# A two-layer encoder with 384 row gathers: a limit on the gathers in flight, and the halo's value products moved in the attention

## The chip, the cores and the metric

The kernel runs on the eight cores of one Trainium2 chip, each with 64 of the 512 tokens. The cores exchange nothing. The metric is device microseconds of the slowest core, as the median of several executions. Names: PE is TensorE, DVE VectorE, ACT ScalarE, POOL GpSimd, SP SyncE (it only issues transfers here).

## The reference, cut to what matters

Two layers. Each is a token mixer with a residual, then a retrieval layer with a residual. The mixer of layer 0 is a gated MLP over chunks, that of layer 1 sliding-window attention with sinks. A token of a 64-token chunk attends to its own chunk and the one before (the halo), so each core computes layer 0 for its own 64 tokens and for 64 halo tokens, and layer 1 for its own alone.

```python
def peer_layer(h, w_query, keys_1, keys_2, expert_u, expert_v):
    ...
    idx = jnp.take_along_axis(cand_i, pos, axis=-1)      # (tokens, 8 heads, 16 experts)
    gate = jax.nn.softmax(top_s, axis=-1)
    ...
        u_sel = expert_u[ic]
        a = jax.nn.gelu(jnp.einsum('td,thkd->thk', xc, u_sel)) * gc
        v_sel = expert_v[ic]
        return jnp.einsum('thk,thkd->td', a, v_sel)
```

Every token picks 128 of 16384 experts, and each expert has a u row and a v row of 1024 float32 numbers. In the attention, `scores = q k^T`, a softmax with a sink, `out = p v`, then the product with `w_o`.

## The kernel before, in words

**Gathers.** An indirect DMA of POOL brings one expert row for each of 128 partitions: 128 x 4 KB = 524 KB. A round is 16 gathers of u and 16 of v. Layer 0 has eight rounds (four heads on two partition halves, for own and halo tokens): 128 u and 128 v gathers. Layer 1 has four rounds: 64 and 64. u rows go to a ring of eight buffers (U_RING), v rows to one of 14 (V_RINGS). Every ring slot has a semaphore of its own, `u_loaded0` to `u_loaded7` and `v_loaded0` to `v_loaded13`, to which a landed gather adds 16.

**Order on POOL.** `gathers(layer)` writes out the order of the issues. In layer 0 the 128 u gathers go with the 64 v gathers of the own tokens between them (v number v after u number 4 + 2v), and then the 64 v gathers of the halo alone; the rotation tables of the attention are worked out after v number 70. In layer 1, v number v goes after u number v + 8, so that u and v alternate and eight v gathers end the layer. A u gather waits for the product of the u row eight before (`dot_done`, DVE), a v gather for the addition of the v row 14 before (`row_added`, PE), and the first u gather of each half round for its experts (`expert_ready`, DVE).

**Who uses the rows.** DVE multiplies each landed u row with the token and sums (L1012, 1.22 us), and routes the next round in between. ACT and DVE make weights from these dots, four at a time, and ACT a diagonal block for each v row (L669). PE adds a v row with two column halves of a matmul with that diagonal (L1422, helper `add_rows`), in order of v. In layer 0, `own_attention(v)` puts pieces of the attention of the own tokens between the v rows.

**Between the layers.** When the 128th v row of layer 0 is added, DVE copies the halo's sum (L1084), and `attention()` on PE, DVE and ACT runs the halo part: transposes of the halo tokens, key product (L1511), value product (`keys_or_values`, L1431, eight matmuls into `accs[1]`), normalisation and rotation of the keys on DVE (up to L1099), transpose of the turned keys (L1517), scores of the halo keys (`scored(1)`, L1498), then by head group r = 0, 1: maximum (L1104), exponentials on ACT (L712), division (L1117), transpose (L1523), copy (L718). Then the value products (L1530), their copies on ACT (L722), the W_o product (L1539), the residual (L1121), and queries and routing of layer 1, before its first gather can go.

**SP.** It loads the weights in 2 MB chunks. The last six (W_o, and the queries of layer 1) wait for `row_added0` 124 and 126, for `q_proj` and, the last of them, for `kv_mm` 4, that is for the halo's value product; then comes the gain of layer 1.

The gathers are issued in `gather_u` (L472) and `gather_v` (L482).

## Time and profile before

| | |
|---|---|
| runs | 867.16 us median of 3 (865.47 to 867.61) |
| profiled execution | 868.93 us |
| its span on the slowest core, 6 | 867.2 us (the cores: 853.4 to 867.2) |
| busy, share of the span | PE 63%, DVE 57%, POOL 50%, ACT 25% |
| DMA | 270.63 MB, mean 312 GB/s |
| q0, the gathers | 202.76 MB, 70.9% of 16 engines' span |
| q1, SP's loads | 67.36 MB, 23.5% |

The span runs from the first to the last instruction of core 6; the time of the execution has what lies around it as well. In the views below, a stretch gives the busy time of PE, PEld (weight load), DVE, ACT and POOL with the number of instructions that fall in it, then the clock granted to TensorE (1.00 is 2.4 GHz, 0.50 is 1.2 GHz), the mean busy share of the 16 DMA engines and their GB/s. A line of the order of time gives the start, the length, engine, source line, operation, what is written and read, how many instructions are merged, and in brackets how long the engine was idle before and what ended that. Issues of transfers (SPq) aren't counted as busy.

### The profile page before, as it was taken

To read this page: it belongs to the slowest core of one execution; us is meant where nothing else is said; L and a number is where in the kernel's file an instruction comes from. 1 tells how busy PE (TensorE), PEld (TensorE's weight loads), DVE (VectorE), ACT (ScalarE), POOL (GpSimd) and SP (SyncE) were. 2 spreads that over 40 slices of the span, in tenths; PEclk is the share of its full clock that TensorE was granted. 3 is DMA by queue.
4 is the path that set the end of the run, shared out by engine and by line. 5 is a ranking of instruction groups with operands and counts; after the bars stand their busy time and mean duration, and the time that the engine had idled before them with its cause. 6 is when DMAs were issued, how large, how long until landed. Compare 5 with 4: busy or idle time off the path is not lost.

```text
span 867.2 us, 8232 instructions; the slowest of 8 cores (853.4 to 867.2 us)
## 1 busy us (share of the span) xinstructions
PE 549.5 (63%) x2855; PEld 219.8 (25%) x2855; DVE 492.4 (57%) x1107; ACT 220.8 (25%) x463; POOL 430.6 (50%) x447
## 2 busy tenths in 40 slices
PE   4999999946574344444433489868783356656556
PEld 1456975423231010100000033312341111101001
DVE  3857999476495776868674410110356666564332
ACT  4655974222111201120120042220330302102010
POOL 6316700074587565656565766550016667555540
PEclk9799999886895555555555589999796675555558
DMA  9999789999999999999999999996969999999992
GB/s 270 339 334 317 245 288 326 334 326 309 321 306 318 327 327 326 322 332 326 327 331 330 324 333 326 320 323 239 321 231 315 354 326 329 333 316 336 326 348 99
DMA packets 62228, 270.63 MB, mean 312 GB/s; under 512 B 7364, under 2 KB 7748, under 8 KB 58348
## 3 DMA queue, kind: packets, MB, share of 16 engines
q0 software_dynamic: 55824, 202.76, 70.9%
q1 hardware_dynamic: 6364, 67.36, 23.5%
q8 instruction: 23, 0.38, 0.2%
q14 instruction: 17, 0.14, 0.0%
HBM read 269.83 MB, written 0.26 MB: 311 GB/s over the span
## 4 chain that ended last, share of the span: by engine, by line
DMA 38%; DVE 13%; POOL 9%; issue 6%; PE 4%; ACT 1%; another core or an unknown queue 1%; DVEq 0%; POOLq 0%; ACTq 0%
DMA arena<-in_u_table,arena 20%; DMA arena<-in_v_table,arena 11%; DVE arena L1012 7%; DMA raw<-in_v_table,arena 6%; POOL arena L472 4%; POOL raw L482 3%; POOL arena L482 2%; PE acc L1422 1%; PE bank L1539 1%; DVE junk L954 1%; DVE routing L955 1%; DVE routing L947 0%; PE pair L1340 0%; PE acc L1431 0%
## 5 line engine op out<-in xcount | busy, mean ns | idle before, releaser
L472 POOL DMA_INDIRECT arena<-in_u_table,arena x192 | 189.1, 985 | 269.8 <-DVE arena L956 131.7
L1422 PE MATMUL acc<-raw,arena 128*64 128x512 f32 x424 | 160.7, 842 | 121.5 <-DMA raw<-in_v_table,arena 90.5
L1012 DVE SCALAR_TENSOR_TENSOR arena<-arena,mid 128x1024 f32<-128x1024 f32 x128 | 155.4, 1218 | 108.5 <-DMA arena<-in_u_table,arena 70.5
L1422 PE MATMUL acc<-arena 128*64 128x512 f32 x344 | 131.6, 857 | 103.9 <-DMA arena<-in_v_table,arena 64.3
L482 POOL DMA_INDIRECT raw<-in_v_table,arena x106 | 102.7, 969 | 45.4 <-issue 30.1
L679 ACT ACTIVATE arena<-arena 128x4 f32<-128x4 f32 x48 | 9.9, 205 | 368.6 <-DVE arena L1012 262.1
L482 POOL DMA_INDIRECT arena<-in_v_table,arena x86 | 82.3, 956 | 40.6 <-issue 21.5
L746 DVE TENSOR_TENSOR wsp<-raw,wsp 128x2048 bf16<-128x2048 f32 x36 | 88.3, 2488 | 18.7 <-ACT wsp L513 18.7
L1422 PEld LDWEIGHTS acc<-raw,arena 128*64 128x64 f32 x424 | 32.7, 171 | 238.5 <-issue 207.7
L1012 DVE SCALAR_TENSOR_TENSOR arena<-arena,pair 128x1024 f32<-128x1024 f32 x48 | 58.4, 1217 | 35.3 <-DMA arena<-in_u_table,arena 30.6
L1422 PEld LDWEIGHTS acc<-arena 128*64 128x64 f32 x344 | 25.3, 173 | 199.2 <-issue 180.1
L513 ACT CAST wsp<-raw 128x2048 bf16<-128x2048 f32 x34 | 62.9, 1897 | 38.6 <-PE pair L1215 20.3
L669 ACT ACTIVATE arena<-twin,arena 128x64 f32<-128x64 f32 x192 | 53.9, 338 | 64.6 <-PE acc L1422 46.9
L1345 PE MATMUL pair<-ident,arena 128*128 128x128 f32 x24 | 6.2, 349 | 59.9 <-issue 45.2
L1340 PE MATMUL pair<-raw,arena 128*64 128x256 f32 x320 | 42.2, 423 | 1.2 <-issue 0.8
L1197 PE MATMUL mid<-wsp,arena 128*128 128x512 bf16 x144 | 38.6, 427 | 3.9 <-ACT wsp L521 3.3
L1229 PE MATMUL bank<-arena,wsp 128*128 128x128 bf16 x576 | 33.0, 219 | 0.2 <-DVE wsp L746 0.2
L1229 PEld LDWEIGHTS bank<-arena,wsp 128*128 128x128 bf16 x576 | 32.4, 98 | 0.5 <-issue 0.3
L1264 PE MATMUL acc<-wsp,arena 128*128 128x512 bf16 x144 | 32.1, 379 | 0.3 <-DVE arena L806 0.3
L1340 PEld LDWEIGHTS pair<-raw,arena 128*64 128x64 f32 x320 | 25.2, 154 | 19.1 <-issue 10.6
L1024 DVE SCALAR_TENSOR_TENSOR arena<-arena,routing 128x4 f32<-128x4 f32 x48 | 10.7, 223 | 27.6 <-ACT arena L679 19.6
L1084 DVE COPY arena<-acc 128x512 f32<-128x512 f32 x1 | 0.7, 692 | 37.1 <-PE acc L1422 37.1
(273 smaller groups left out, 623.7 us busy)
## 6 DMA issues: line engine op xcount, KB each, us to landing
raw<-in_stream SPq DMA_DIRECT2D x25, 2048.0 KB, 11.9
wsp<-in_stream SPq DMA_DIRECT2D x5, 2048.0 KB, 24.6
arena<-in_u_table,arena POOLq DMA_INDIRECT x192
raw<-in_stream SPq DMA_DIRECT2D x4, 512.0 KB, 11.2
raw<-in_v_table,arena POOLq DMA_INDIRECT x106
arena<-in_v_table,arena POOLq DMA_INDIRECT x86
xres<-in_x_main SPq DMA_DIRECT2D x1, 512.0 KB, 4.6
arena<-in_mix_main POOLq DMA_DIRECT2D x1, 512.0 KB, 13.6
```

Source lines behind the costliest of these rows:

```text
L472: pool.indirect_dma_start(u_rows[g % U_RING], None, u_tables[layer], bass.IndirectOffsetOnAxis(ap=expert[:, r, k:k + 1], axis=0)) \
L482: pool.indirect_dma_start(v_row(layer, v), None, v_tables[layer], bass.IndirectOffsetOnAxis(ap=expert[:, r, k:k + 1], axis=0)) \
L513: nc.scalar.copy(parts(c)[0][:, at], raw[c % RAW][:, at]).then_inc(hi_done, 1)
L669: nc.scalar.activation(diag[v % DIAGS], twin[:, 0:OWN], ACT.Copy, scale=dots[:, r, k:k + 1]).then_inc(sem("diag_ready" + n), 1)
L746: nc.vector.tensor_tensor(parts(c)[1][:, at], raw[c % RAW][:, at], parts(c)[0][:, at], ALU.subtract).then_inc(lo_done, 1)
L1012: nc.vector.scalar_tensor_tensor(u_rows[g % U_RING], u_rows[g % U_RING], 1.0, x_, ALU.mult, ALU.mult, accum_out=dots[:, r, k:k + 1]).then_ ...
L1024: nc.vector.scalar_tensor_tensor(dots[:, r, at], dots[:, r, at], grec[:, r:r + 1], gates[:, r, at], ALU.mult, ALU.mult).then_inc(sem("weig ...
L1197: mm = nc.tensor.matmul(bank, hT[a_][:, k, :], w[b][:, k, :], start=i == 0 and k == 0, stop=False)
L1229: mm = nc.tensor.matmul(bank[:, at], w[b][:, k, at], hT[a_][:, k, :], start=k == 0 and i == 0, stop=k == KT - 1 and i == 2)
L1264: mm = nc.tensor.matmul(accs[half], y_T[c % 2][a_][:, f, :], w[b][:, f, 512 * half:512 * half + 512], start=c == 0 and f == 0 and i == 0, ...
L1340: mm = nc.tensor.matmul(bank[OWN * z:OWN * z + OWN, 0:256], x_, w[:, k, 256 * z:256 * z + 256], start=k == 0, stop=k == KT - 1)
L1422: mm = nc.tensor.matmul(acc_[OWN * half:OWN * half + OWN, :], diag[v % DIAGS], v_row(layer, v)[:, 512 * half:512 * half + 512], start=laye ...
```

## The change

Three edits. (1) Ahead of every gather POOL also waits until an earlier gather has landed, so that at most max(3, (left + 1) // 2) are in flight, where left counts the gathers of this layer that are not out yet. (2) On PE the halo's value product goes from behind the key product to behind `scored(1)`, and DVE takes its result after the division of both head groups and no longer before. (3) The four value products go by head group first: both halves z of group 0 after `prob_T` 1, then both of group 1 after `prob_T` 2; `pv_mm` rises after each matmul of group 1.

```diff
@@ -266,6 +266,12 @@
         def value_due(v):
 
             return WEIGHED + 2 * v
+
+        U_BEFORE = ROUNDS[0] * TOPK // U_RING
+
+        def flights(left):
+
+            return max(3, (left + 1) // 2)
 
         def group_of(r):
 
@@ -463,12 +469,21 @@
             def gathers(layer):
                 n, rounds = f"{layer}", ROUNDS[layer]
 
+                landed = []
+
+                def in_flight():
+                    at = len(landed) - flights(2 * TOPK * rounds - len(landed))
+                    if at >= 0:
+                        pool.wait_ge(landed[at][0], landed[at][1])
+
                 def gather_u(r, k):
                     g = r * TOPK + k
                     if k % PIECE == 0:
                         pool.wait_ge(sem("expert_ready" + n), g // PIECE + 1)
                     if g >= U_RING:
                         pool.wait_ge(sem("dot_done" + n), g - U_RING + 1)
+                    in_flight()
+                    landed.append((sem(f"u_loaded{g % U_RING}"), 16 * (U_BEFORE * layer + g // U_RING + 1)))
                     pool.indirect_dma_start(u_rows[g % U_RING], None, u_tables[layer],
                                             bass.IndirectOffsetOnAxis(ap=expert[:, r, k:k + 1], axis=0)) \
                         .then_inc(sem(f"u_loaded{g % U_RING}"), 16)
@@ -479,6 +494,8 @@
                         pool.wait_ge(sem("row_added" + n), v - V_RINGS + 1)
                     elif layer == 0 and v in (V_RING, V_RING + 4):
                         pool.wait_ge(sem("q_mm"), 4 if v == V_RING else 6)
+                    in_flight()
+                    landed.append((sem(f"v_loaded{v % V_RINGS}"), 16 * (v_before(layer, v) + v // V_RINGS + 1)))
                     pool.indirect_dma_start(v_row(layer, v), None, v_tables[layer],
                                             bass.IndirectOffsetOnAxis(ap=expert[:, r, k:k + 1], axis=0)) \
                         .then_inc(sem(f"v_loaded{v % V_RINGS}"), 16)
@@ -1001,7 +1018,7 @@
                         x_ = gain_b[:, :] if r == HALO_TURNS[0] else pair[:, :]
                     for k in range(TOPK):
                         g = r * TOPK + k
-                        before = (ROUNDS[0] * TOPK // U_RING) * layer
+                        before = U_BEFORE * layer
                         if layer == 0 and g == 0:
                             dve.wait_ge(sem("mid_ready"), 2)
                         elif layer == 0 and g == HALO_AT:
@@ -1105,10 +1122,6 @@
                     link(nc.vector.scalar_tensor_tensor(smax[:, at], smax[:, at], HD ** -0.5, sink[:, at], ALU.mult, ALU.max))
                     nc.vector.tensor_tensor(esink[:, at], sink[:, at], smax[:, at], ALU.subtract)
                     nc.vector.tensor_scalar(nmax[:, at], smax[:, at], -1.0, None, ALU.mult).then_inc(sem("max_ready"), 1)
-                dve.wait_ge(sem("kv_mm"), 4)
-                halo = slice(OWN, P)
-                nc.vector.scalar_tensor_tensor(qkv[halo, 768:1024], accs[1][halo, 0:256], rstd[halo, 7:8], bqkv[halo, 768:1024],
-                                               ALU.mult, ALU.add).then_inc(sem("qkv_ready"), 1)
                 for r in range(2):
                     at = slice(4 * r, 4 * r + 4)
                     dve.wait_ge(sem("prob_exp"), r + 1)
@@ -1117,6 +1130,10 @@
                     nc.vector.tensor_tensor(prob[:, r, :, :], prob[:, r, :, :],
                                             srec[:, at].unsqueeze(2).broadcast_to([P, 4, P]), ALU.mult) \
                         .then_inc(sem("prob_ready"), 1)
+                dve.wait_ge(sem("kv_mm"), 4)
+                halo = slice(OWN, P)
+                nc.vector.scalar_tensor_tensor(qkv[halo, 768:1024], accs[1][halo, 0:256], rstd[halo, 7:8], bqkv[halo, 768:1024],
+                                               ALU.mult, ALU.add).then_inc(sem("qkv_ready"), 1)
                 dve.wait_ge(sem("wo_mm"), 1)
                 nc.vector.tensor_tensor(x2c, x1c, pb[7][:, :], ALU.add).then_inc(sem("x2_ready"), 1)
 
@@ -1511,25 +1528,25 @@
                         mm = nc.tensor.matmul(pb[6][OWN * z:OWN * z + OWN, 0:2 * HD], x_[:, k % 4, k // 4, :],
                                               kv[:, k, 2 * HD * z:2 * HD * z + 2 * HD], start=k == 0, stop=k == KT - 1)
                 mm.then_inc(sem("kv_mm"), 1)
-                keys_or_values(accs[1][OWN:P, 0:256], x_, kv, KT)
-
                 pe.wait_ge(sem("turned"), 2)
                 nc.tensor.transpose(pb[5][:, 0:P], halo_turned, ident[:, :]).then_inc(sem("k_tr"), 1)
                 pe.wait_ge(sem("k_T"), 2)
                 scored(1).then_inc(sem("qk_mm"), 1)
+                keys_or_values(accs[1][OWN:P, 0:256], x_, kv, KT)
                 for r in range(2):
                     pe.wait_ge(sem("prob_ready"), r + 1)
                     for b in range(4):
                         mm = nc.tensor.transpose(pb[4 + r][:, P * b:P * b + P], prob[:, r, b, :], ident[:, :])
                     mm.then_inc(sem("prob_tr"), 1)
                 pe.wait_ge(sem("qkv_ready"), 5)
-                pe.wait_ge(sem("prob_T"), 2)
-                for z, bank in enumerate((pb[6], mids[0])):
-                    for r in range(2):
+                for r in range(2):
+                    pe.wait_ge(sem("prob_T"), r + 1)
+                    for z, bank in enumerate((pb[6], mids[0])):
                         at = HD * SLOTS + 256 + HD * (2 * z + r)
                         mm = nc.tensor.matmul(bank[HD * r:HD * r + HD, 0:256], qkv[:, at:at + HD],
                                               prob_T[:, r, :, OWN * z:OWN * z + OWN], start=True, stop=True)
-                    mm.then_inc(sem("pv_mm"), 1)
+                        if r == 1:
+                            mm.then_inc(sem("pv_mm"), 1)
                 for i in range(2):
                     wait_direct(D_WO + i)
                 for k in range(KT):
```

## Rows read from the trace of the kernel before

**Rows 1.** The page's slices, DMA line: mean busy share in tenths
```profile
DMA  9999789999999999999999999996969999999992
```

**Rows 2.** Cores: span and mean granted clock
```profile
core 6: 867.2 us, clock 0.721
```

**Rows 3.** Chain that ended last (page): shares of the span by line
```profile
DMA arena<-in_u_table,arena 20%; DMA arena<-in_v_table,arena 11%; DVE arena L1012 7%; DMA raw<-in_v_table,arena 6%; POOL arena L472 4%; POOL raw L482 3%; POOL arena L482 2%; PE acc L1422 1%; PE bank L1539 1%; DVE junk L954 1%; DVE routing L955 1%; DVE routing L947 0%; PE pair L1340 0%; PE acc L1431 0%
```

**Rows 4.** Stretches, core 6: length, busy us by engine, clock, DMA share, GB/s
```profile
780.00:843.00 63.00, 35.55 (x72) 5.82 (x72) 24.49 (x47) 9.29 (x29) 33.96 (x36) 0.50 0.99 335
843.00:849.00 6.00, 3.55 (x8) 0.65 (x8) 2.14 (x3) 0.00 (x0) 0.00 (x0) 0.59 0.84 341
849.00:855.00 6.00, 3.74 (x16) 0.91 (x16) 1.77 (x5) 1.27 (x5) 0.00 (x0) 1.00 0.25 98
855.00:861.00 6.00, 5.09 (x22) 1.14 (x20) 0.00 (x0) 0.00 (x0) 0.00 (x0) 1.00 0.08 31
```

**Rows 5.** Stretches of core 6 at the end of layer 0
```profile
588.00:592.00 4.00, 4.00 (x48) 1.27 (x44) 0.00 (x0) 0.00 (x0) 0.00 (x0) 1.00 0.89 334
592.00:600.00 8.00, 6.10 (x22) 1.84 (x20) 0.00 (x0) 0.00 (x0) 0.00 (x0) 0.79 0.35 140
```

**Rows 6.** Order of time, core 6, end of layer 1: start us, us, engine
```profile
834.40 0.94 POOL L482 DMA_INDIRECT raw<-in_v_table,arena  x1 [0.30 <-issue]
...
835.65 0.94 POOL L482 DMA_INDIRECT raw<-in_v_table,arena  x1 [0.30 <-issue]
...
860.80 1.08 PE L1422 MATMUL acc<-raw,arena 128*64 128x512 f32 x4 [0.17 <-DMA raw<-in_v_table,arena]
...
862.03 1.08 PE L1422 MATMUL acc<-raw,arena 128*64 128x512 f32 x4 [0.16 <-DMA raw<-in_v_table,arena]
```

**Rows 7.** Order of time, core 6, end of layer 0
```profile
599.73 3.56 SPq L367 DMA_DIRECT2D raw<-in_stream  x4
...
602.65 1.08 PE L1422 MATMUL acc<-arena 128*64 128x512 f32 x4 [0.18 <-DMA arena<-in_v_table,arena]
```

**Rows 8.** Order of time, first gather of layer 1: cores 6, 4, 0
```profile
645.46 0.94 POOL L472 DMA_INDIRECT arena<-in_u_table,arena  x1 [61.21 <-DVE arena L956]
...
651.98 1.22 DVE L1012 SCALAR_TENSOR_TENSOR arena<-arena,mid 128x1024 f32<-128x1024 f32 x1 [1.97 <-DMA arena<-in_u_table,arena]
...
643.30 0.94 POOL L472 DMA_INDIRECT arena<-in_u_table,arena  x1 [59.58 <-DVE arena L956]
...
648.57 1.22 DVE L1012 SCALAR_TENSOR_TENSOR arena<-arena,mid 128x1024 f32<-128x1024 f32 x1 [0.71 <-DMA arena<-in_u_table,arena]
...
636.71 0.94 POOL L472 DMA_INDIRECT arena<-in_u_table,arena  x1 [61.21 <-DVE arena L956]
...
641.30 1.22 DVE L1012 SCALAR_TENSOR_TENSOR arena<-arena,mid 128x1024 f32<-128x1024 f32 x1
```

**Rows 9.** Stretch of core 7 while core 6 is almost idle
```profile
646.00:651.00 5.00, 0.00 (x0) 0.00 (x0) 3.57 (x14) 0.21 (x1) 3.92 (x5) 0.50 1.01 403
```

**Rows 10.** Order of time, core 6, attention between the layers
```profile
607.83 3.62 PE L1431 MATMUL acc<-wsp,arena 128*64 128x256 f32 x16
...
610.26 0.29 DVE L1099 TENSOR_TENSOR arena<-arena 128x128 f32<-128x128 f32 x1
...
611.37 0.33 PE L1517 MATMUL pair<-ident,arena 128*128 128x128 f32 x1
...
615.08 0.49 DVE L1110 SCALAR_TENSOR_TENSOR wsp<-acc,small,wide 64x256 f32<-64x256 f32 x1
...
616.81 1.11 PE L1523 MATMUL pair<-ident,arena 128*128 128x128 f32 x4 [4.05 <-DVE arena L1117]
...
620.17 1.12 PE L1530 MATMUL bank<-arena,wsp 128*64 128x256 f32 x4 [0.77 <-ACT arena L718]
...
621.91 9.14 PE L1539 MATMUL bank<-raw,arena 128*64 128x512 f32 x32
```

**Rows 11.** Stretch of core 6 in attention
```profile
616.00:620.00 4.00, 2.23 (x8) 1.43 (x8) 1.75 (x5) 2.25 (x9) 0.00 (x0) 0.50 0.95 303
```

## The prediction, made before the changed kernel ran

> **What bounds the kernel now.** I read the page's DMA line first, then the cores, the chain that ended last, the stretches at the two places where the gathers run out, and the attention between the layers. The DMA engines are nine tenths busy or more in all but five of forty slices, and the last slice, at two tenths, is the emptiest [rows 1]. Core 6 is the slowest [rows 2], and on its chain 37% of the span is waiting for u and v rows to land [rows 3]. So the gathers set the pace, and what can be won lies where the DMA engines are not all at work.
>
> That is so in two places. On core 6 the DMA engines work at 335 GB/s with share 0.99 from 780 to 843 us. Then nothing more is issued, the last gather having gone out at 835.65 [rows 6], and the share falls to 0.84, 0.25 and 0.08 in three stretches of 6 us [rows 4]. A share of 0.08 is little more than one engine of sixteen. The engines have drifted apart: the fast ones are through their queue while one still has many gathers before it, and a row can't be used until all sixteen parts are there. The last rows arrive 862.03 - 860.80 = 1.23 us apart [rows 6]. This is close to what PE itself needs for a row; as DMA is named for both idle times, I take landings to set it. The same at the end of layer 0: share 0.89 for 4 us, then 0.35 for 8 us [rows 5], and the last row starts at 602.65 [rows 7].
>
> **What stands in the two tails.** From 843 to 861 the engines moved 6 x (341 + 98 + 31) = 2820 KB [rows 4]. At 335 GB/s this is 8.4 us, and it took 18: at most **9.6 us** to be had. From 588 to 600 they moved 4 x 334 + 8 x 140 = 2456 KB [rows 5], 7.3 us of work in 12; with the 2.65 us up to 602.65 [rows 7], of which I count 2.6, at most **7.3 us**.
>
> **Part 1, the limit.** In the code, a gather that goes out with L left (itself included) waits until the one that lies max(3, (L+1)//2) back has landed. In layer 1 the ring of eight u rows allows some 16 in flight, so the new wait is the stricter one for the last 30 gathers; in layer 0 the 14 v rows allow 14, and it binds for the last 26. Before these it waits for what landed long ago. Each wait is one more instruction on POOL's queue. Gathers issued back to back are 835.65 - 834.40 = 1.25 us apart [rows 6], with 0.30 us between them, while the stretch before moved one gather of 524 KB in 524/335 = 1.56 us [rows 4]. So POOL has 0.31 us to spare for each, and I price the instruction at nothing; without that cover it would be some hundredths of a us each. Behind a waiting gather stand only later gathers (the rotation tables of layer 0 are queued before the limit binds), and PE waits for their landings.
>
> The gain: a fast engine that is held back leaves bandwidth to the slow one, which then does a gather in about 1.25 us and not 1.56. But the limit can hold an engine only once its own lead exceeds what is allowed, and the allowance shrinks by one for every two gathers. It takes away the lead late, and while it does, held engines idle as they did before. Bounds are none of the 9.6 and 7.3 us, and all of them. I take half, since a schedule that begins at 16 and ends at 3 leaves a mean of about half the drift standing: **-4.8** and **-3.7 us**. This is the softest number of the sum.
>
> The price: with three in flight, three gathers need one turn-round, from POOL's issue to the landing being seen. The trace has it where the queue was empty, at the first gather of layer 1. Core 6: 651.98 - 645.46 = 6.5 us; core 4: 648.57 - 643.30 = 5.3; core 0: at most 641.30 - 636.71 = 4.6, since there DVE came later than the row [rows 8]. I take the middle one, 5.3, because in the tail the neighbour that shares the memory (rows 9 show such a pair) is neither idle nor at full rate. That is 1.77 us for a gather against 1.25. Three in flight hold for the last six gathers: 6 x (1.77 - 1.25) = **+3.1 us** for each layer. The two gathers with four in flight need 1.33 and cost 0.2, left out. Bounds: at 4.6 us 6 x 0.28 = 1.7; at 6.5 us 6 x 0.92 = 5.5. So layer 1 gives -4.8 + 3.1 = -1.7 and layer 0 -3.7 + 3.1 = -0.6.
>
> The Trainium skill (DMA: Bandwidth & Descriptors, Anatomy of one DMA) puts such a transfer at about 2.0 us plus the bytes over 436 GB/s. By it, an estimate, the turn-round would be 3.2 us, three in flight would still give 1.07 us for a gather, the floor would cost nothing and the sum would be 6.2 us lower. Every row of rows 8 that times a landing is above that, so I keep the rows.
>
> At the end of layer 0 SP sends the first W_o chunk once row 123 is added (599.73 [rows 7]). With the last four gathers further apart its packets now share the engines with two of them. Nothing if it starts late enough, at most about one gather's time, 1.3 us; I count 0 and keep 1.3 for the range.
>
> **Part 2, the halo's values behind the scores.** The eight value matmuls (16 records, 3.62 us from 607.83) stand ahead of the transpose of the turned keys. DVE had these keys at 610.26 + 0.29 = 610.55, and PE took them at 611.37 [rows 10]. Behind the scores the transpose can start some 0.1 us after DVE: **-0.7 us** for everything that follows. The values then run from about 612.0 to 615.7, where PE only waited for the softmax; its first transposes would now start at 616.81 - 0.7 = 616.1. So the values are hidden with 0.4 us to spare. DVE's 0.49 us of L1110 [rows 10] goes behind both probability products and lies beside PE's second transposes. SP's load of D_Q1+2, which waits for the values, goes out some 4 us later; the DMA engines are full of earlier chunks then (share 0.95 [rows 11]), so this costs nothing. If that cover were gone it would cost up to those 4 us.
>
> **Part 3, value products by head group.** From the start of the products (620.17) to the first W_o matmul (621.91) are 1.7 us [rows 10]. Two of the four matmuls now go ahead, after the first copy, and only one stands between the second copy and attn_T: half of 1.12 us, so **-0.5 us**. The wait for qkv_ready 5 stands ahead of both groups, but L1110 is over before the transposes of the second group are.
>
> **Sum:** -1.7 - 0.6 - 0.7 - 0.5 = -3.5 us. The profiled execution took 868.93 us around its span of 867.2, and would come to 865.4. The median of the runs shown is 1.77 us lower, so 867.16 - 3.5, rounded: **863.7 us**.
>
> **Rivals.**
> *A, the forecast:* the tails shorten by more than the floor costs. 863.7, chance 0.50.
> *B, floor and recovery cancel.* For: while core 6 was idle, from 646 on, core 7 ran at 403 GB/s [rows 9], not 335. So what one core leaves its neighbour, its mate, takes, and an engine held on core 6 may speed core 7 rather than core 6's slow engine. Then a third of 16.9 us comes back, 5.6, against 6.2 for the floors, and the 1.2 us of attention stand: 867.16 + 6.2 - 5.6 - 1.2 = 866.6. The Trainium skill (HBM Reference, Specifications) says that the two cores of a pair share one domain's bandwidth and that one alone gets well above its half; rows 9 agree. Against: both mates' tails overlap. Chance 0.25.
> *C, slower: three in flight starve the queue.* The place is the last six gathers of each layer, the price 5.5 us for each at a turn-round of 6.5 us (core 6 of rows 8), and a quarter of 16.9 us comes back, since a short queue idles every engine: 11.0 - 4.2 - 1.2 = +5.6, 872.8. It decides once 12 x (t/3 - 1.25) is above the 8.5 + 1.2 us that A has, from t = 6.2 us. Against: two of three cores of rows 8 are below that. Chance 0.18.
> *D, the clock in attention.* PE now stands almost idle from 608 to 612 while it waits for the turned keys, and the granted clock may fall to 1.2 GHz under the values; it fell to 0.50 after the idle time ahead of 616.81 before [rows 10, 11]. The values would take 7.2 us and delay the transposes by 3.6 - 0.4 = 3.2 us: -0.3 in all, 866.9. On the other side the clock may hold under W_o, whose 9.14 us began at half clock, and give 2 us. Chance of the bad half 0.07.
> That the change does not do what it says would need landings that are seen before the waits are reached; 16 in flight against 3 rules it out.
>
> **How the numbers follow.** A measurement of this kernel can tell 0.3%, 2.6 us. Faster by more: A and a little of D's good side, 0.52. Within: B and D, 0.30. Slower: C, 0.18. The range runs from A with three quarters recovered and a turn-round of 4.6 us (-12.7 + 3.4 - 1.2 = -10.5, of which I cut the last part as unlikely) to C's near half: 857.5 to 870.5. A's own range is 858 to 865.
>
> **What would show it.** In the stretches before the last landing the share stays above 0.5 until some 5 us before the end, and no stretch of 6 us is near 0.08; the last six issues of POOL are about 1.8 us apart, and last issue to last landing falls from 26 us to about 6. Near 2.2 us apart is C. The transpose of the turned keys follows DVE within 0.2 us. If shares are level and the end has still not moved, B is right. The forecast is wrong if the layer 0 tail or the final tail grows.

## The result, and the profile after

The changed kernel takes **893.25 us** (median of 4, 884.61 to 904.86) against 866.81 of the kernel before beside it: ratio **1.0273, 95% interval 1.0185 to 1.0362**. Run once more beside three experiments it took 888.12 against 871.10, ratio 1.0186 (1.0148 to 1.0223). So the forecast, 863.7 and faster, missed in size and in sign. The ratio leaves out one of the four executions, the profiled one, in which cores 0 and 1 ran at a lower clock and 14 us or more above the others; what follows is read on core 6, which was not disturbed, as before.

The cores and core 6's forty slices, against [rows 1, 2]:

```profile
core 1: 903.1 us, clock 0.707
core 6: 870.4 us, clock 0.725
```

```profile
DMA  9999889999999999999999999999819999999995
```

The last slice has risen from two tenths to five: the limit did fill the end of layer 1. Now the place where the time went. The order of time of core 6 at the end of layer 0, against [rows 7] (L499 is `gather_v`, L1439 `add_rows`, L373 SP's chunks, L1101 the copy of the halo's sum, L1084 before):

```profile
584.69 0.94 POOL L499 DMA_INDIRECT raw<-in_v_table,arena  x1 [1.75 <-DMA raw<-in_v_table,arena]
...
588.22 0.94 POOL L499 DMA_INDIRECT arena<-in_v_table,arena  x1 [0.80 <-DMA raw<-in_v_table,arena]
588.78 6.29 SPq L373 DMA_DIRECT2D raw<-in_stream  x4
...
591.45 2.28 PE L1439 MATMUL acc<-raw,arena 128*64 128x512 f32 x8 [2.77 <-DMA raw<-in_v_table,arena]
592.07 0.94 POOL L499 DMA_INDIRECT arena<-in_v_table,arena  x1 [2.91 <-DMA raw<-in_v_table,arena]
...
600.57 1.98 PE L1439 MATMUL acc<-arena 128*64 128x512 f32 x4 [6.84 <-DMA arena<-in_v_table,arena]
...
608.38 1.98 PE L1439 MATMUL acc<-arena 128*64 128x512 f32 x4 [5.84 <-DMA arena<-in_v_table,arena]
610.40 0.69 DVE L1101 COPY arena<-acc 128x512 f32<-128x512 f32 x1 [48.75 <-PE acc L1439]
```

The first of SP's 2 MB chunks goes out at 588.78, 0.56 us after the last gather but one and 3.3 us ahead of the last; three more follow within the 6.29 us of its line. The rows of these last two gathers are used 12.4 and 16.3 us after their issue. Before, the chunks went out at 599.73, when every gather had been out for over 15 us and PE was at the last rows [rows 7]. The stretches, against [rows 5]:

```profile
588.00:592.00 4.00, 1.23 (x8) 0.23 (x4) 0.00 (x0) 0.00 (x0) 0.94 (x1) 1.00 1.02 310
592.00:596.00 4.00, 1.60 (x8) 0.23 (x4) 0.00 (x0) 0.00 (x0) 0.94 (x1) 1.00 0.97 384
596.00:600.00 4.00, 0.00 (x0) 0.00 (x0) 0.00 (x0) 0.00 (x0) 0.00 (x0) 0.57 0.99 332
600.00:604.00 4.00, 1.98 (x4) 0.32 (x4) 0.00 (x0) 0.00 (x0) 0.00 (x0) 0.50 0.99 319
604.00:608.00 4.00, 0.00 (x0) 0.00 (x0) 0.00 (x0) 0.00 (x0) 0.00 (x0) 0.50 1.01 367
...
612.00:616.00 4.00, 3.38 (x32) 3.29 (x32) 0.82 (x3) 0.26 (x1) 0.00 (x0) 0.50 0.97 324
```

The engines are full and PE is idle: a busy share near 1.00 says nothing of whose bytes are moved. The DMA view of the stretch 592 to 600 us (queue, records, MB, share) says it:

```profile
q1 hardware_dynamic: 154, 2.26, 72.9%
q0 software_dynamic: 163, 0.60, 24.9%
```

About as many records of SP's queue (q1) as of the gathers (q0), but 2.26 MB/154 = 14.7 KB each against 0.60/163 = 3.7 KB. So the engines serve the two queues in near-equal numbers of rows, and a row of a chunk is 16 KB, a row of a gather 4 KB. The gathers get 0.60/2.86 = 21% of the bytes. From 600 to 608 us, with one gather left, it is 156 records against 127, and 16% of the bytes. At a fifth of 335 GB/s a gather of 524 KB takes 7.8 us, and the last two rows are 608.38 - 600.57 = 7.81 us apart. The Trainium skill (DMA: Bandwidth & Descriptors, Queues, rings and completion order) says that each engine goes round its queues packet by packet; the near-equal counts agree with that. Whether the queues alternate row by row or in groups of rows, the counts don't tell.

The granted clock fell to 0.50 while PE stood idle and was still there from 612 to 616, so the attention began at half clock. Its key product took 3.68 us, against 1.97 in attn_only below, on the same core:

```profile
613.11 3.68 PE L1528 MATMUL bank<-wsp,arena 128*64 128x128 f32 x32 [0.62 <-DVE arena L880]
```

At the end of layer 1, the last six issues of core 6 and the last rows, against [rows 6]:

```profile
848.18 0.94 POOL L499 DMA_INDIRECT arena<-in_v_table,arena  x1 [1.65 <-DMA raw<-in_v_table,arena]
...
856.58 0.94 POOL L499 DMA_INDIRECT arena<-in_v_table,arena  x1 [3.01 <-DMA arena<-in_v_table,arena]
...
859.08 0.95 POOL L499 DMA_INDIRECT raw<-in_v_table,arena  x1 [0.30 <-issue]
...
862.61 3.76 PE L1439 MATMUL acc<-raw,arena 128*64 128x512 f32 x8 [0.18 <-DMA raw<-in_v_table,arena]
866.41 0.69 DVE L1156 TENSOR_TENSOR xres<-xres,acc 128x512 f32<-128x512 f32 x1 [18.57 <-PE acc L1439]
```

and its stretches, against [rows 4]:

```profile
849.00:855.00 6.00, 3.64 (x14) 0.68 (x12) 0.00 (x0) 0.00 (x0) 2.00 (x3) 0.99 0.76 238
855.00:861.00 6.00, 2.16 (x8) 0.45 (x8) 0.00 (x0) 0.00 (x0) 2.83 (x3) 1.00 0.65 213
861.00:867.00 6.00, 4.84 (x12) 0.78 (x12) 0.58 (x1) 0.00 (x0) 0.00 (x0) 0.72 0.36 143
```

From last issue to last addition are 866.41 - 859.08 = 7.3 us, where the prediction expected a fall from 26 to about 6: the limit did what it says. But the issues are (859.08 - 848.18)/5 = 2.2 us apart, the mark that the prediction set for rival C, and the share is 0.76 and 0.65 and not full.

### The profile page after: what moved, and what is told of

It reads as the page before. It is cut to its first block, busy times and chain, and to the rows that moved or that the text cites. A ratio compares the mean times of both kernels' runs of the same rounds, so it can differ in the third digit from the quotient of the medians.

```text
span 903.1 us, 8475 instructions; the slowest of 8 cores (866.6 to 903.1 us)
## 1 busy us (share of the span) xinstructions
PE 568.4 (63%) x2855; PEld 237.7 (26%) x2855; DVE 487.3 (54%) x1107; ACT 221.2 (24%) x463; POOL 420.5 (47%) x447
## 4 chain that ended last, share of the span: by engine, by line
DMA 25%; PE 9%; issue 8%; DVE 6%; POOL 3%; another core or an unknown queue 2%; ACT 1%; POOLq 0%; DVEq 0%; ACTq 0%
DMA raw<-in_v_table,arena 12%; DMA arena<-in_v_table,arena 9%; PE acc L1439 5%; DMA arena<-in_u_table,arena 4%; DVE arena L1029 3%; POOL arena L487 1%; POOL arena L499 1%; PE bank L1556 1%; POOL raw L499 1%; PE acc L1448 1%; PE bank L1528 0%; PE pair L1357 0%; PE pair L1332 0%; DVE routing L972 0%
## 5 line engine op out<-in xcount | busy, mean ns | idle before, releaser
L487 POOL DMA_INDIRECT arena<-in_u_table,arena x192 | 186.4, 971 | 298.0 <-DVE arena L973 145.6
L1439 PE MATMUL acc<-raw,arena 128*64 128x512 f32 x424 | 162.5, 836 | 128.0 <-DMA raw<-in_v_table,arena 84.1
L1439 PE MATMUL acc<-arena 128*64 128x512 f32 x344 | 130.8, 836 | 105.1 <-DMA arena<-in_v_table,arena 68.9
L499 POOL DMA_INDIRECT raw<-in_v_table,arena x106 | 103.1, 972 | 63.9 <-issue 26.4
L499 POOL DMA_INDIRECT arena<-in_v_table,arena x86 | 82.1, 955 | 50.2 <-issue 23.4
L763 DVE TENSOR_TENSOR wsp<-raw,wsp 128x2048 bf16<-128x2048 f32 x36 | 84.5, 2379 | 31.0 <-ACT wsp L530 30.9
L1439 PEld LDWEIGHTS acc<-raw,arena 128*64 128x64 f32 x424 | 35.0, 172 | 243.5 <-issue 199.7
L1439 PEld LDWEIGHTS acc<-arena 128*64 128x64 f32 x344 | 28.5, 173 | 193.5 <-issue 184.4
L1214 PE MATMUL mid<-wsp,arena 128*128 128x512 bf16 x144 | 42.9, 463 | 4.1 <-ACT wsp L538 2.6
L1281 PE MATMUL acc<-wsp,arena 128*128 128x512 bf16 x144 | 38.5, 436 | 0.0
L1246 PE MATMUL bank<-arena,wsp 128*128 128x128 bf16 x576 | 38.5, 239 | 0.0
L1246 PEld LDWEIGHTS bank<-arena,wsp 128*128 128x128 bf16 x576 | 38.0, 108 | 0.2
L1101 DVE COPY arena<-acc 128x512 f32<-128x512 f32 x1 | 0.7, 691 | 44.8 <-PE acc L1439 44.8
```

The source lines that it names most:

```text
L487: pool.indirect_dma_start(u_rows[g % U_RING], None, u_tables[layer], bass.IndirectOffsetOnAxis(ap=expert[:, r, k:k + 1], axis=0)) \
L499: pool.indirect_dma_start(v_row(layer, v), None, v_tables[layer], bass.IndirectOffsetOnAxis(ap=expert[:, r, k:k + 1], axis=0)) \
L763: nc.vector.tensor_tensor(parts(c)[1][:, at], raw[c % RAW][:, at], parts(c)[0][:, at], ALU.subtract).then_inc(lo_done, 1)
L1214: mm = nc.tensor.matmul(bank, hT[a_][:, k, :], w[b][:, k, :], start=i == 0 and k == 0, stop=False)
L1246: mm = nc.tensor.matmul(bank[:, at], w[b][:, k, at], hT[a_][:, k, :], start=k == 0 and i == 0, stop=k == KT - 1 and i == 2)
L1281: mm = nc.tensor.matmul(accs[half], y_T[c % 2][a_][:, f, :], w[b][:, f, 512 * half:512 * half + 512], start=c == 0 and f == 0 and i == 0, ...
```

## The experiments

Each run is compared with the kernel before on its own chip. In the first column the floor is the least number of gathers that the limit allows in flight, and SP's gate the number of rows of layer 0 that must be added before SP sends its first W_o chunk (124 where none is given); runs with the same letter ran on the same chip. Three phases are read off every core's order of time; the table has the median of the eight cores. **Tail 0**: from the issue of the 27th gather from the end of layer 0, just ahead of those for which the limit binds, to the copy of the halo's sum. **Attention**: from that copy to the residual. **Tail 1**: from the issue of the 32nd gather from the end of layer 1 to the final addition.

| kernel (floor, SP's gate) | chip | ratio (95%) | tail 0 | attention | tail 1 |
|---|---|---|---|---|---|
| before | | 1 | 61.0 | 26.1 | 73.9 |
| the change (3, 124) | | 1.0273 (1.0185 to 1.0362) | 75.1 | 25.8 | 74.5 |
| attn_only: no limit | a | 0.9971 (0.9956 to 0.9986) | 60.9 | 23.8 | 73.5 |
| limit_l1: layer 1 only | a | 1.0012 (0.9995 to 1.0030) | 61.7 | 23.6 | 75.2 |
| limit_l0: layer 0 only | a | 1.0167 (1.0140 to 1.0195) | 77.2 | 25.9 | 72.0 |
| sp_after_128 (3, 128) | a | 1.0014 (0.9999 to 1.0028) | 62.7 | 24.2 | 76.0 |
| sp_4k (3, 124) | b | 1.0116 (1.0083 to 1.0148) | 67.4 | 25.9 | 74.7 |
| chunks_early: no limit, 112 | b | 1.0129 (1.0102 to 1.0156) | 73.0 | 23.6 | 73.6 |
| l1_floor6: layer 1 only, 6 | b | 0.9948 (0.9929 to 0.9967) | 62.2 | 23.6 | 69.1 |
| floor6_after_128 (6, 128) | b | 0.9926 (0.9902 to 0.9950) | 59.6 | 23.9 | 69.8 |
| change_again (3, 124) | c | 1.0186 (1.0148 to 1.0223) | 75.9 | 26.1 | 76.2 |
| value_move_only: no limit | c | 0.9929 (0.9892 to 0.9966) | 61.7 | 23.6 | 72.5 |
| floor6_gate_124 (6, 124) | c | 0.9965 (0.9932 to 0.9998) | 59.9 | 23.8 | 67.8 |
| attn_after_128: no limit, 128 | c | 0.9965 (0.9929 to 1.0001) | 61.2 | 24.1 | 73.8 |
| attn_again | d | 0.9973 (0.9938 to 1.0007) | 62.1 | 23.6 | 74.3 |
| floor3_again (as limit_l1) | d | 0.9987 (0.9956 to 1.0017) | 62.1 | 23.6 | 76.0 |
| floor6_again (as l1_floor6) | d | 0.9939 (0.9906 to 0.9971) | 62.5 | 23.9 | 70.2 |
| both_again (as floor6_after_128) | d | 0.9922 (0.9888 to 0.9956) | 60.0 | 24.0 | 72.3 |

### Which part of the change costs

The limit is taken out, or kept in one layer (`layer > 1` is never true):

```diff
-                    if at >= 0:
+                    if at >= 0 and layer > 1:     # attn_only
+                    if at >= 0 and layer == 1:    # limit_l1
+                    if at >= 0 and layer == 0:    # limit_l0
```

**attn_only.** 

> The two attention edits without the limit on gathers. Theory 1 (the whole slowdown is the weight chunks of SP that overtake the last gathers of layer 0, which only the limit exposes): the attention shortens by 1.2 to 1.5 us, nothing else moves, ratio 0.998 to 0.999, about 865.4. Theory 2 (three gathers in flight starve the DMA queue at the end of each layer): the same, since the limit is off. Theory 3 (the moved value product drops the clock in the attention and delays it): 869 to 872.

**limit_l1.** 

> The attention edits and the limit, in layer 1 alone. Theory 1: layer 1 has no weight chunk at its end, so this is 1 to 3 us faster than the kernel before, 864 to 866, ratio 0.996 to 0.999. Theory 2: the floor of three costs some 5 us at the end of layer 1, 870 to 873, ratio above 1.003.

**limit_l0.** 

> The attention edits and the limit, in layer 0 alone. Theory 1: nearly the whole loss of the change is here, ratio 1.02 to 1.03, 884 to 893; the last two rows of layer 0 land only 10 us or more after their issue, beside the first weight chunks. Theory 2: half of the loss, ratio about 1.012, and the last gathers of layer 0 land some 5 to 7 us after their issue.

Nearly all the loss is in layer 0: limit_l0 lies 2.0% above attn_only, limit_l1 0.4%. In limit_l0 tail 0 is 16 us longer, and the attention loses the 2 us that it had gained. Neither theory gave these ratios by itself: limit_l0 (1.0167) and limit_l1 (1.0012) each lie between what the two expected, so both layers cost something. attn_only gained more than its 1.2 to 1.5 us, 2.3 in the attention.

**change_again**, the change itself beside three other runs. 

> The change itself once more, beside the other three on one chip. The limit in layer 0 alone gave +1.7% and in layer 1 alone +0.1% against the kernel before (each with the attention edits, which alone gave -0.3%); if the two act one after the other and don't feed each other, the whole is +1.7 +0.1 +0.3 = +2.1%, 885 us. If the cores that the chunks hold back drag their neighbours in layer 1 as well, it is 890 or more.

It came out at +1.9%, near the +2.1% of its parts; the parts act one after the other, and the first measurement of the change (+2.7%, its interval begins at 1.9) was at the high end. Against the row of before, the three medians add up to 14.4 us for the change, of some 24 measured, and to 17.2 for change_again, of some 16; what else the first measurement holds, no run tells.

### What in layer 0 costs: the chunks beside the last gathers

sp_after_128 is the whole change with one number of SP's altered:

```diff
-            sp.wait_ge(sem("row_added0"), TOPK * PH - 4)
+            sp.wait_ge(sem("row_added0"), TOPK * PH)
```

> The whole change, but SP starts its first W_o chunk when row 128 of layer 0 is added and not at row 124. Theory 1: the last gathers have the DMA engines to themselves, the copy of the halo's sum comes some 10 to 15 us earlier than in the changed kernel, the W_o product has its chunks in time or waits up to 2 us for them; ratio 0.994 to 1.002, 862 to 869. Theory 2: the start of SP's chunks doesn't matter, the ratio stays above 1.015.

12.4 and 13.2 us of tail 0 go (75.1 and 75.9 to 62.7) and the time is within 0.3% of before. So most of the cost in layer 0 isn't the waits on POOL by themselves, but the chunks that go out while two gathers are still to be served. The other side, the same harm without any limit, is chunks_early: no limit, and the W_o chunks 12 and 14 rows sooner.

```diff
-            sp.wait_ge(sem("row_added0"), TOPK * PH - 4)
+            sp.wait_ge(sem("row_added0"), TOPK * PH - 16)
...
-                if i == D_WO + 1:
+                if i == D_Q1:
                     sp.wait_ge(sem("row_added0"), TOPK * PH - 2)
```

> Attention edits, no limit at all, but both W_o chunks released when row 111 is added in place of 123 and 125; the others stay at 125. All gathers of layer 0 but the last one or two are out by then. Theory 1 (chunks beside gathers that are still in flight delay them, limit or not): 4 MB are 12.5 us at 335 GB/s, of which up to 7.3 lie where the engines stood idle before, so the tail of layer 0 grows by 5 to 12 us against the same kernel with the chunks at 123 and 125, and the time is 872 to 879. Rival (only a gather issued behind the chunks suffers, which needs the limit): tail and time as without the edit, about 867.

Tail 0 grew by 12 us, the upper end of what was expected; the time, 881.0 us, lies just above the 879 that closed its range, 1.3% above before. Its core 6, in order of time (of the four chunks of the first line two go out at 582, the others after 614):

```profile
582.28 32.92 SPq L373 DMA_DIRECT2D raw<-in_stream  x4
...
594.98 1.98 PE L1439 MATMUL acc<-arena 128*64 128x512 f32 x4 [7.38 <-DMA arena<-in_v_table,arena]
602.28 1.97 PE L1439 MATMUL acc<-arena 128*64 128x512 f32 x4 [0.66 <-DMA arena<-in_v_table,arena]
604.02 2.81 PE L1439 MATMUL acc<-raw,arena 128*64 128x512 f32 x8
```

and the queues from 588 to 600 us:

```profile
q1 hardware_dynamic: 211, 3.19, 75.1%
q0 software_dynamic: 213, 0.79, 23.6%
```

Again near-equal numbers of rows, with a fifth of the bytes for the gathers; once the 4 MB are in, the other rows come at their usual 1.25 us. The limit is only what brings gathers and chunks together.

sp_4k leaves gate and limit as in the change, and cuts each of the six chunks into four transfers with 4 KB rows:

```diff
-                sp.dma_start(dst[:, :], stream[NSPLIT + i]).then_inc(loaded, 16)
+                for j in range(4):
+                    at = slice(CH // 4 * j, CH // 4 * (j + 1))
+                    sp.dma_start(dst[:, at], stream[NSPLIT + i, :, at]).then_inc(loaded, 16)
...
-                pe.wait_ge(loaded, 16 * (before + 1))
+                pe.wait_ge(loaded, 16 * (before + (4 if i >= D_WO else 1)))
```

> The whole change, with SP's last six weight chunks each issued as four parts of 1024 columns, so that a row of a transfer is 4 KB, as a gather's is, and no longer 16 KB; same bytes, same buffers, same waits. Theory 1a (the chunks take the engines from the last two gathers of layer 0 because each of their turns on an engine moves four times the bytes): the last gather lands within about 8 us of its issue and not 16, the tail of layer 0 is 8 to 10 us shorter, and the time is about 872. Theory 1b (what decides is that the chunks are issued ahead of these gathers, or how many transfers stand in the queues, not the size of their rows): the tail stays at 74 us or more on undisturbed cores, and the time near 884; with sixteen transfers in place of four it may even be longer.

Queues and order of time of its core 6 (the queues from 606 to 614 us):

```profile
q0 software_dynamic: 272, 1.00, 47.1%
q1 hardware_dynamic: 364, 1.36, 45.4%
```

```profile
605.55 0.95 POOL L501 DMA_INDIRECT arena<-in_v_table,arena  x1 [0.98 <-DMA raw<-in_v_table,arena]
...
611.77 1.98 PE L1441 MATMUL acc<-arena 128*64 128x512 f32 x4 [3.83 <-DMA arena<-in_v_table,arena]
...
616.11 1.98 PE L1441 MATMUL acc<-arena 128*64 128x512 f32 x4 [2.37 <-DMA arena<-in_v_table,arena]
```

Records are now of equal size, the gathers get 42% of the bytes, and the last two rows are 4.3 us apart and not 7.8. Tail 0 falls by 8 us, as expected; the time, 880 us, stays above the 872 expected, since 5 us of tail 0 remain against sp_after_128 and the attention still starts cold. By these tails the size of the rows is over half of the harm, and that they share at all the rest. One thing isn't separated: the 16 issues are spread over 17.2 us, where the change has its four within 6.3, so the bytes also come forward later.

### The floor of three, and whether the narrowing brings anything

```diff
-            return max(3, (left + 1) // 2)
+            return max(6, (left + 1) // 2)
```

**l1_floor6**, with the limit in layer 1 alone: 

> Attention edits, limit in layer 1 alone, floor six in place of three. Theory (the 3.6 us by which the limit in layer 1 lost against the attention edits alone are the floor of three: too few in flight for a turn-round near 6 us): six in flight need 5.3/6 = 0.9 us for a gather, less than POOL's 1.25, so nothing is lost and some drift comes back: 864 to 867, and the last issue to the last landing is 10 to 13 us. Rival (the loss is the narrowing as a whole, since an engine held back on one core feeds its neighbour and not the slow engine): 869 to 871, as with the floor of three.

**floor6_after_128**, both layers and SP's gate at 128: 

> The whole change with floor six in both layers, and SP's first W_o chunk only when all 128 rows of layer 0 are added. If both causes are named rightly (chunks in layer 0, floor of three in both layers), this is 3 to 6 us below the same gate with the floor of three (870.1): 864 to 867, at or below the attention edits alone. If the later chunks cost what the shorter tail brings (the W_o product waited 1.5 us for its chunk at this gate), it is 867 to 870.

l1_floor6 came out within its range, at 865.7 us. floor6_after_128, at 862.5, is faster than expected: 0.9% below the same gate with a floor of three, where 3 to 6 us (0.3 to 0.7%) were expected, though the two ran on different chips.

To compare without a change of chip, four of these kernels ran once more side by side. **attn_again:** 

> Both attention edits and no limit, the base for the three that follow on the same chip. 0.3 to 0.5% below the kernel before, 866 to 868.

**floor3_again:** 

> Attention edits and the limit with its floor of three in layer 1 alone. Theory (three in flight are slower than what the narrowing brings back): 3 to 4 us above the attention edits alone, as on the first chip. Rival (the first comparison was noise): within 1 us of them.

**floor6_again:** 

> The same with a floor of six. Theory: 1 to 3 us below the attention edits alone and 5 below the floor of three, since the tail of layer 1 was 67 to 73 us on the first chip against 69 to 76 without a limit and 71 to 77 with three. Rival (what six shorten, the other cores take): level with the attention edits alone.

**both_again:** 

> The whole change with a floor of six in both layers and SP's first W_o chunk behind all 128 rows. Theory: a further 1 to 3 us below the floor of six in layer 1 alone, 861 to 864, the fastest of the four. Rival (the W_o product and the queries, whose chunks come later, eat it): level with the floor of six in layer 1 alone.

On chip d the intervals overlap. The floor of three lies 0.1% above no limit, where 3 to 4 us were expected, so by the times alone its rival, noise, isn't ruled out; a floor of six lies 0.3% below no limit and the whole version 0.2% below that, in the expected order. The tails say more. Tail 1 without a limit, with a floor of six and with a floor of three: 73.5, 69.1 and 75.2 on chips a and b, 74.3, 70.2 and 76.0 on d. So the narrowing brings back 4.1 to 4.4 us, and going from six to three costs 5.8 to 6.1. The last seven issues, as a median over the cores, are 1.23 us apart before, 1.75 with six and 2.24 with three. So of the step from six to three 6 x (2.24 - 1.75) = 2.9 us lie in the last six intervals, where the prediction had the price. Nearly as much lies ahead of them: from the 12th to the 7th issue from the end three takes 9.1 us and six 6.4, for there the floor of three already allows only five or four. Core 6 of l1_floor6, its end in stretches and in order of time:

```profile
842.00:848.00 6.00, 5.50 (x18) 1.26 (x16) 0.00 (x0) 0.00 (x0) 2.83 (x3) 0.70 0.99 332
848.00:854.00 6.00, 4.50 (x18) 0.91 (x16) 0.69 (x1) 0.00 (x0) 0.00 (x0) 1.00 0.48 183
```

```profile
845.51 0.95 POOL L499 DMA_INDIRECT raw<-in_v_table,arena  x1 [0.30 <-issue]
...
853.29 0.69 DVE L1156 TENSOR_TENSOR xres<-xres,acc 128x512 f32<-128x512 f32 x1 [13.13 <-PE acc L1439]
```

The share is 0.99 until 848, and 853.29 - 845.51 = 7.8 us after the last issue all is done, sooner than the 10 to 13 expected. A floor of three ends no sooner after its last issue (7.3), it only gets there later.

**floor6_gate_124**, the whole change with a floor of six and SP's gate where it was: 

> The whole change with floor six, SP's gate where it was. Theory: what does the harm is a gather issued behind the chunks. With six in flight the last gather goes out when gather 121 has landed, ahead of row 123's addition and so ahead of the chunks; only what is still under way meets them. The tail of layer 0 is then 62 to 66 us and the time 865 to 869. Rival (any gather in flight beside the chunks is held up by as much, as with the early chunks): the tail is 70 us or more and the time 874 or more.

Tail 0 is 59.9, shorter than expected: with six in flight the last gather is out before the gate opens. But on cores 1 and 2 the attention took 26.4 and 25.6, with the key product at 3.68 and 3.26 us, and on core 1 tail 0 was 65.7, so there the chunks may still have met some rows. **attn_after_128**, the gate alone: 

> Attention edits, no limit, SP's gate at 128 rows. In the kernel before row 123 is added 3 us before the last row, so the chunks meet only the end of the last landings. Theory: the gate by itself is worth no more than 0.5 us and costs the wait of the W_o product for its chunk, 1 to 2 us: 867 to 869, so that the floor of six, not the gate, is what takes the whole change with both below the attention edits alone. Rival (the chunks hurt even without a limit): 864 to 866.

Tail 0 is as without it (61.2), so the gate by itself gives nothing. The ratio lies where attn_only's does, inconclusive within its interval. The late gate has a price: in sp_after_128 the W_o product waited for its chunk.

```profile
619.58 7.13 PE L1556 MATMUL bank<-raw,arena 128*64 128x512 f32 x32 [1.48 <-DMA raw<-in_stream]
```

### The two attention edits

value_move_only has the value products in their old order and no limit. 

> No limit; the halo's value product behind the scores, the value products in their old order. Theory (most of what the attention edits gain is the clock: with the value product at 611 to 615 PE is not idle ahead of the W_o product, which then runs in 7.1 us and not 9.1): the W_o product takes 7.1 us, the attention of core 6 is 24 us and not 27.3, and the time is 867.5 or so, within 0.6 us of both edits. Rival (the order of the products carries it): W_o at 9 us and attention near 26.5.

Attention takes 23.6 us in it, as with both edits: the new order of the products is worth nothing that these runs show. With it the products begin 0.5 us sooner (14.8 us after the copy of the halo's sum and not 15.3, medians of the cores), but W_o begins no sooner (16.7 and 16.6). Core 6 of attn_only, against [rows 10] (L1528 was L1511, L1116 L1099, L1532 L1517, L1448 L1431, L1539 L1523, L1556 L1539):

```profile
605.46 1.97 PE L1528 MATMUL bank<-wsp,arena 128*64 128x128 f32 x32 [0.37 <-DVE arena L880]
...
609.70 0.29 DVE L1116 TENSOR_TENSOR arena<-arena 128x128 f32<-128x128 f32 x1
610.05 0.33 PE L1532 MATMUL pair<-ident,arena 128*128 128x128 f32 x1 [2.62 <-DVE arena L1116]
...
611.36 3.67 PE L1448 MATMUL acc<-wsp,arena 128*64 128x256 f32 x16
...
615.49 0.65 PE L1539 MATMUL pair<-ident,arena 128*128 128x128 f32 x4 [0.46 <-DVE arena L1130]
...
619.51 7.09 PE L1556 MATMUL bank<-raw,arena 128*64 128x512 f32 x32
```

```profile
616.00:620.00 4.00, 3.04 (x18) 1.62 (x18) 1.36 (x3) 1.92 (x4) 0.00 (x0) 1.00 1.08 352
```

The transpose follows DVE's result at once and, on every core, stands 7.6 - 6.8 = 0.8 us nearer to the copy. The values lie in what was an idle stretch of 4 us, and the clock stays at 1.00 (2.4 GHz) where it had fallen to 0.50 [rows 11]. The transposes take 0.65 us and not 1.11, and the W_o product 7.09 and not 9.14. On core 6 the attention falls by 27.3 - 23.4 = 3.9 us, of which 0.8 are the transpose, 2.05 W_o and 1.1 what stands between.

Core 6 is the best case of the eight. On the other seven cores of attn_only the value product took 4.57 to 6.01 us and not 3.67. Core 2 shows why, with the clock low under it:

```profile
610.66 5.35 PE L1448 MATMUL acc<-wsp,arena 128*64 128x256 f32 x16
```

```profile
610.00:614.00 4.00, 3.96 (x41) 2.45 (x42) 2.43 (x10) 3.28 (x13) 0.00 (x0) 0.62 0.91 311
```

So there PE comes to the transposes of the probabilities 13.1 us or more after the copy, where they stood at 13.0 before and at 12.3 on core 6 of attn_only: the 0.8 us of the transpose are gone again. What stays is what follows at full clock. W_o took 7.53 to 9.14 us over the cores before, median 7.9, and 7.09 on all but one of attn_only; the attention falls by 2.3 us in the median and not by 3.9.

## Why the prediction was wrong

**The step that failed** is the last paragraph of part 1: "its packets now share the engines with two of them. Nothing if it starts late enough, at most about one gather's time, 1.3 us; I count 0". It measured 12.4 and 13.2 us of tail 0 (75.1 and 75.9 against 62.7), and another 2 us through the half clock at the start of the attention (25.8 and 26.1 against 24.2; the key product took 3.4 to 3.7 us on every core of both and 1.97 in sp_after_128). So the tail of layer 0 grew, which the prediction had named as a sign against it. The situation was seen rightly, a gate on rows added against gathers that the limit makes late, but priced wrongly three times: the gate lets four chunks (8 MB) out within 6.3 us, not one; the sharing is even in rows and not in bytes, 14.7 KB against 3.7; and the bound of one gather's time had no row under it. The code and the trace of before could have given a better one: a chunk's row is 16 KB and a gather's 4 KB, and four chunks at 335 GB/s are 25 us, beside which a gather issued late runs at a fifth.

**The floor was mis-sized.** 3.1 us for a layer, from a turn-round of 5.3. In layer 1 three in flight came round in 3 x 2.24 = 6.7 us, a little beyond the 6.5 that was the upper bound, and against a floor of six it cost 5.8 to 6.1. By the prediction's own formula 6.7 us give 6 x (2.24 - 1.25) = 5.9, but that the two agree is luck: six in flight weren't issued 1.25 us apart either, and about half of the cost lies in the gathers with four and five in flight, of which the prediction left out 0.2 us. Why the turn-round is longer than at the start of the layer, no run tells. In layer 0 the floor cost 62.7 - 59.8 = 2.9 (three against six, both at gate 128; 59.8 is the mean of 59.6 and 60.0), near the 3.1.

**The recovered drift** of layer 1 was about right: 4.8 forecast, 4.1 to 4.4 measured with a floor of six, less whatever that floor costs itself. The other three kernels with a floor of six scatter more, 2.0 to 6.0 us below those without a limit. In layer 0 it was 1.6 to 2.1 us (61.2 to 59.6, 62.1 to 60.0) where 3.7 were forecast; why less, no run tells. With the floor of three the sum is +1.7 in layer 1, where the forecast had -1.7.

**The attention** gained more than forecast, 2.3 us against 1.2, and partly by another way. The transpose came 0.8 us sooner (forecast 0.7), but "the values are hidden with 0.4 us to spare" held only where the clock did: on seven of eight cores of attn_only it fell under the value product, which then held up the next transposes. That is the mechanism of rival D's bad half, to which 0.07 was given, at a smaller size: the next transposes stand 1.0 us behind those of core 6 in the median, not 3.2. D's good half came on the same cores behind it, in the transposes and W_o. The products by group gave nothing, forecast 0.5. In the change the clock was low once more, at the start, through the idle time ahead of the attention, which D did not have.

**The rivals.** C had about the right price of the floor in layer 1 and the mark, 2.2 us between issues, but for both layers and without the chunks; it would have given 872.8. B's neighbour effect was not tested, since no run limits one core of a pair alone; tail 1 recovered its half without it. No rival held the chunks, which make most of the loss.

**A version better than both kernels** came out: the whole change with a floor of six and SP's first chunk behind row 128, 0.9926 (0.9902 to 0.9950) and 0.9922 (0.9888 to 0.9956) of before, 862.52 and 870.27 us where the kernel before took 869.82 and 877.27. By the medians, against the attention edits without a limit, layer 1 gives 3.7 us of it (73.5 to 69.8), on chip d 2.0, and layer 0 1.6 to 2.1; the attention gives 2.

## What to carry to other kernels

When a change makes transfers later, list every transfer on another queue whose start hangs on progress and not on these transfers: it keeps its place, and the late ones now meet it. Price such a meeting by rows against rows, not by bytes. A limit on what is in flight needs a floor of at least the turn-round under load divided by the time for one transfer, by this case an estimate of 6.7/1.25, between five and six; measure the turn-round where the limit will act. Only three and six were run, and with six the gathers were still 1.75 us apart.

## What the runs showed of the hardware

- Between POOL's gathers and SP's chunks the engines share by rows, in near-equal numbers while several gathers are under way (154 against 163, 211 against 213), so rows of 16 KB get about four times the bytes of rows of 4 KB; with equal rows the gathers' part rose from 21% to 42%.
- The clock of TensorE in the attention depends on what PE did before it: on core 6 1.00 from 616 to 620 us with the values in the gap, 0.50 without. After rows that came 7.8 us apart the key product took 3.68 us (1.97 in attn_only), while the W_o product, with the values ahead of it, again took 7.09. Under the values themselves the clock fell on seven of eight cores of attn_only, which made 3.67 us into 4.57 to 6.01.
- Three gathers in flight come round in 6.7 us at the end of layer 1, 2.2 us a gather, where the deep queues of rows 4 give 1.56.
